# Two-layer hybrid trunk with experts: the last four weight units of layer 1 queue behind the experts' rows, the output gates move to ScalarE's queue, each spread gate has its own count

**Profile.** The page is one execution under the profiler, slowest core; times in us unless marked ns, Lnnn a source line. Parts: engine busy times, 40 slices in busy tenths (PEclk is TensorE's granted clock), DMA queues, the critical chain, the costliest instruction groups (busy, mean ns, idle before and its releaser), DMA issues. The chain is left out here.

```text
span 1692.5 us, 19564 instructions
## 1 busy us (share of the span) xinstructions
PE 1369.9 (81%) x8144; PEld 755.0 (45%) x8144; DVE 517.3 (31%) x999; ACT 280.9 (17%) x690; POOL 201.2 (12%) x221
## 2 busy tenths in 40 slices
PE   5899988858977789777828978997798778977783
PEld 3544544444544454444404446654444444544441
DVE  0161223462312222222213365525222212322223
ACT  1122324221100010000012213412010000100001
POOL 0020010101210111111001141000111111110100
PEclk9899999878999999999968988998899999999996
DMA  9626658868999999999991122016699999999993
GB/s 340 253 102 210 222 186 317 325 236 306 423 424 424 424 425 423 425 422 424 391 368 54 63 100 52 1 29 252 273 422 425 424 424 425 422 425 424 424 395 135
DMA packets 113185, 517.79 MB, mean 306 GB/s; under 512 B 37280, under 2 KB 43104, under 8 KB 88520
## 3 DMA queue, kind: packets, MB, share of 16 engines
q1 hardware_dynamic: 85800, 494.66, 72.4%
q0 software_dynamic: 10752, 13.48, 2.3%
q10 hardware_dynamic: 16544, 8.38, 1.7%
HBM read 514.26 MB, written 23.15 MB: 318 GB/s over the span
## 5 line engine op out<-in xcount | busy, mean ns | idle before, releaser
L2371 PE MATMUL ps<-ring,e_xT 128*64 128x256 f32 x3968 | 480.2, 395 | 105.8 <-DMA ring<-in_moe_w_gate 53.0
L2371 PEld LDWEIGHTS ps<-ring,e_xT 128*64 128x64 f32 x3968 | 295.8, 137 | 310.7 <-issue 106.0
L2385 PE MATMUL ps<-ring,e_hidT 128*64 128x512 f32 x992 | 226.5, 597 | 43.9 <-DMA ring<-in_moe_w_down 43.4
L2429 POOL DMA_INDIRECT expert_rows<-e_y,table x64 | 64.7, 1011 | 767.2 <-DVE e_y L2544 767.2
L2385 PEld LDWEIGHTS ps<-ring,e_hidT 128*64 128x64 f32 x992 | 74.8, 136 | 155.5 <-issue 108.1
L2544 DVE COPY e_y<-ps 128x512 f32<-128x512 f32 x64 | 44.3, 692 | 299.6 <-PE ps L2385 299.6
L1126 PE MATMUL ps<-ring,hT 128*128 128x512 f32 (+1 forms) x288 | 120.9, 576 | 5.0 <-ACT hT L337 5.0
L2552 DVE RECIPROCAL e_sig<-e_sig 128x256 f32<-128x256 f32 x64 | 112.2, 1753 | 2.2
L2550 DVE TENSOR_SCALAR e_sig<-e_sig 128x256 f32<-128x256 f32 x64 | 18.9, 295 | 303.9 <-ACT e_sig L2511 303.9
L2511 ACT ACTIVATE e_sig<-ps 128x256 f32<-128x256 f32 x64 | 24.6, 384 | 523.8 <-PE ps L2371 523.8
L1126 PEld LDWEIGHTS ps<-ring,hT 128*128 128x128 f32 x288 | 54.9, 195 | 62.4 <-issue 55.2
(11 more groups left out here) (333 smaller groups left out, 1235.7 us busy)
## 6 DMA issues: line engine op xcount, KB each, us to landing
ring<-in_moe_w_gate SPq DMA_DIRECT2D x62, 2048.0 KB, 26.8
ring<-in_moe_w_up SPq DMA_DIRECT2D x62, 2048.0 KB, 26.9
ring<-in_moe_w_down SPq DMA_DIRECT2D x62, 2048.0 KB, 27.0
ring<-in_ada_w SPq DMA_DIRECT2D x24, 2048.0 KB, 12.0
ring<-in_even_w_in SPq DMA_DIRECT2D x5, 2048.0 KB, 18.6
ring<-in_odd_w_in SPq DMA_DIRECT2D x3, 2048.0 KB, 27.0
ring<-in_even_w_out SPq DMA_DIRECT2D x2, 2048.0 KB, 12.7
held<-in_moe_w_gate SPq DMA_DIRECT2D x2, 2048.0 KB, 9.0
```

Of the source, the lines that this page charges most:

```text
L2371: ins = nc.tensor.matmul(T.ps[f * BLK:(f + 1) * BLK, bank, 0:FF // 2].rearrange("p (q b) -> p q b", b=2), mine, weights[:, c, f], start=(c ...
L2385: ins = nc.tensor.matmul(T.ps[n * BLK:(n + 1) * BLK, bank, :], mine, weights[:, j, n * HALF:(n + 1) * HALF], start=(j == 0), stop=(j == FC ...
L2429: nc.gpsimd.indirect_dma_start(out=T.y_dram, out_offset=plan.targets(done), in_=y[:, done % 2, :], in_offset=None, bounds_check=4 * TOK - ...
```

**Timings so far.**

| what | before |
|---|---|
| time, median of 2 runs | 1694.57 us (1693.25 to 1695.89) |
| profiled execution, its own time | 1694.3 us |
| its span in the trace | 1692.5 us |
| TensorE (PE) busy | 1369.9 us (81%) |
| VectorE (DVE) busy | 517.3 us (31%) |
| ScalarE (ACT) busy | 280.9 us (17%) |
| GpSimd (POOL) busy | 201.2 us (12%) |
| HBM over the span | 318 GB/s |

**Computes.**

```python
def trunk_layer(x, l, mod, P, cache):
    sh1, sc1, g1, sh2, sc2, g2 = mod
    h = rmsnorm(x, P['norm1_g'][l]) * (1 + sc1) + sh1
    if l % 2 == 0:
        out, new = even_mixer(h, l // 2, P, cache)
    else:
        out, new = odd_mixer(h, l // 2, P, cache)
    x = x + g1 * out
    h = rmsnorm(x, P['norm2_g'][l]) * (1 + sc2) + sh2
    x = x + g2 * hier_moe(h, l, P)
    return x, new

def hier_moe(h, l, P):
    # top 1 of 4 groups, top 2 of its 8 experts, weights from the two softmaxes
    ...
    y = moe_experts(xt, expert_id, weight, P['moe_w_gate'][l], P['moe_w_up'][l], P['moe_w_down'][l])

# of moe_experts, for the tokens xb that chose expert e:
    (jax.nn.silu(xb @ w_gate[e]) * (xb @ w_up[e])) @ w_down[e]
```

**Patch.**

`LATER = 4` takes the last four loads (two units of layer 1's input projection, two of its output projection) out of the expert stage of layer 0 and issues them in `stage_odd`, after the experts' rows and the stage's small loads. In `stage_output` the two gate rows are loaded by ScalarE at its start, and no longer by SyncE. In `Combine`, each of the four spread gates counts by itself, and VectorE waits for the one that it reads.

```diff
+LATER = 4
...
@@ stage_output
         @block.sync
         def _(sp):
-            for g in range(2):
-                sp.dma_start(gate[:, g, :], spread(T.mod_dram[l, g, 2 * D:3 * D])).then_inc(gate_in[g].sem, gate_in[g].adds(16))
             with nc.allow_non_contiguous_dma(reason="the router's narrow weights"):
...
         @block.scalar
         def _(act):
+            for g in range(2):
+                act.dma_start(gate[:, g, :], spread(T.mod_dram[l, g, 2 * D:3 * D])).then_inc(gate_in[g].sem, gate_in[g].adds(16))
             turns.copy_out(act, nc.scalar.copy, 0)
...
@@ Combine.spread_gate
         for g in range(2):
             for n in range(2):
-                ins = T.nc.tensor.matmul(T.ps[:, self.banks[g][n], :], T.c("ident", 2)[:, g:g + 1].broadcast_to([2, P]),
-                                         self.gate_row[:, n * HALF:(n + 1) * HALF], start=True, stop=True)
-        ins.then_inc(self.gate_spread.sem, self.gate_spread.adds(1))
+                T.nc.tensor.matmul(T.ps[:, self.banks[g][n], :], T.c("ident", 2)[:, g:g + 1].broadcast_to([2, P]),
+                                   self.gate_row[:, n * HALF:(n + 1) * HALF], start=True, stop=True).then_inc(
+                                       self.gate_spread.sem, self.gate_spread.adds(1))
...
@@ Combine.add
-            if t == 0 and a == 0:
-                dve.wait_ge(self.gate_spread.sem, self.gate_spread.at(1))
+            if t < 2:
+                dve.wait_ge(self.gate_spread.sem, self.gate_spread.at(2 * t + a + 1))
...
@@ stage_odd, SyncE, after combine.load(sp) and eleven small loads
-            T.load_ahead(sp, units[0], units[-1] + 1)
+            T.load_ahead(sp, units[0] - LATER, units[-1] + 1)
...
@@ stage_experts, SyncE
-            T.load_ahead(sp, first, first + N_RING_UNITS)
+            T.load_ahead(sp, first, first + N_RING_UNITS - (LATER if l == 0 else 0))
```

**Predicted.** The prediction took one DMA queue, served in order, to bound the kernel where layer 1 begins. Its terms, 17.8 + 3.2 + 0.3 = 21.3 off 1694.6, gave 1673.3; it forecast 1674 us, range 1668 to 1684.

**After the run.** Change in run time: -1.1%.

| what | before | after |
|---|---|---|
| time, median of 2 runs | 1694.57 us (1693.25 to 1695.89) | 1676.43 us (1674.47 to 1678.38) |
| ratio after to before | | 0.9888, 95% interval 0.9871 to 0.9904 |
| profiled execution, its own time | 1694.3 us | 1678.38 us |
| its span in the trace | 1692.5 us | 1676.5 us |

The kernel is 18.1 us faster, 1.1%; the interval of the ratio makes that 16.3 to 21.9 us. The profiled execution of after was the slower of its two runs, so the spans differ by 16.0 us only.

The account below looks back on a forecast made before the run.

Parts of the forecast that it names:

- the first term: Start of layer 1: moving four units from in front of the rows starts the first gated multiplication 17.8 us sooner.
- the undisturbed stretch: End of layer 1's experts, no weights behind: last store to first multiplication takes 6.52 + 5.72 = 12.24 us without the 3.25.
- two weight units left in front: Start of layer 1: the two remaining units should have landed by the time the rows are asked for.
- The four moved units: Layer 1: they have the DMA engines' idle time, are needed over 40 us later, and should cost nothing.
- The forecast's way to a slower kernel: Layer 1's input projection: four held-back units land late, about 19.8 us for 8 MB, plus contention; about 1697 us.
- One count per spread gate at the end: End of the kernel: one count per spread gate removes 3.25 us more, entered in the sum as 3.2.
- The gates over ScalarE's queue: Layer 0's output stage: gives at most 0.5 us, entered as 0.3, and nothing in layer 1.

**Why the prediction was right, and where its sum was off.**

The forecast was 1674 us (1668 to 1684), a gain of 21.3 us made of three terms: 17.8 at the start of layer 1, 3.2 at the end of the kernel, 0.3 in layer 0's output stage. It took 1676.43 us, 18.1 us less than before. The interval of that gain, 16.3 to 21.9 us, holds the forecast too, so what the sum had wrong is read from the traces. In the two profiled executions 21.3 less 2.0 (size of the first term), 0.9 (the clock), 0.8 (the rest of layer 1) and 1.5 us (scatter ahead of the change) leaves 16.1, and their spans differ by 16.0.

**Main cause: the experts' rows no longer stand behind four weight units.** In the kernel before, SyncE handed out the last weight units of layer 1 until 862.73 and only at 864.00 asked for the gate row and the experts' rows. They stood behind four units that nothing needed yet (2048, 1664, 2048 and 2048 KB, 7808 KB in all). At 864 the first of these was just landing, and the other three, 5760 KB, were still to come; at the 405 GB/s that the engines moved from 864.0 to 875.4 that is an estimated 14.6 us. DMA issues of the kernel before from 852 to 862 (transfer, queue, operation, count, KB each, median us to landing), its request for the first rows, and ScalarE's first weighing, the multiplication by the first expert's weight:

```profile
ring<-in_odd_w_out SPq DMA_DIRECT2D x2, 2048.0 KB, 18.4
ring<-in_odd_w_in SPq DMA_DIRECT2D x1, 1664.0 KB, 19.4
expert_rows<-e_y,table POOLq DMA_INDIRECT x1, 6.3
...
odd_nat_area<-expert_rows SPq DMA_DIRECT2D x2, 512.0 KB, 16.3
...
880.35 0.72 ACT L1647 ACTIVATE odd_nat_area<-odd_nat_area,weights 128x512 f32<-128x512 f32 x1 [33.21 <-DMA odd_nat_area<-expert_rows]
```

And the first rows of the kernel after:

```profile
odd_nat_area<-expert_rows SPq DMA_DIRECT2D x2, 512.0 KB, 4.2
```

That first weighing came 27.6 us after layer 0's last expert store; after the change it comes 12.7 us after it. Of these 14.9 us, 2.7 come from asking sooner (8.6 us after the store in place of 11.3), and 12.2 from the rows' way through the queue (first weighing 4.1 us after the gate row is asked for in place of 16.3). With the load order alone changed, the kernel took 1683.6 us, 11.5 us less than the 1695.1 of the kernel before, measured beside it. With the old order of loads, but the rows on ScalarE's queue beside the weights, it took 1690.4 us, 4.7 us less: the place in the queue is only a part of the cost, the bytes still to be moved are the other. The mechanism was forecast, and it holds.

**The size of that term was 2 us too large.** I took the undisturbed stretch from layer 1's end (12.24 us from last store to first gated multiplication) as the model for layer 0's end, and so 17.8 us of gain. Measured: 14.23 us, a gain of 15.8. The step that failed is that the two weight units left in front "should have landed by the time the rows are asked for" and so cost nothing. They had landed, near 860 for a request at 862.77, but the last store landed beside them after 5.6 us, against 3.5 in layer 1, and the stage can't end before that (ScalarE waits for that store at the stage's end). With all six units moved it landed after 3.5 us and the request went out 6.7 us after the store in place of 8.6.

**The four moved units made nothing wait,** as forecast. In after TensorE starts the input products with no wait on weights. The forecast's way to a slower kernel, which had them land late for 19.8 us, did not come; with six units moved a first trace of it shows, a wait of 1.01 us. (The 19.8 us price four full units; they hold 7808 KB, which is 18.9 us at 424 GB/s.)

**One count per spread gate at the end: forecast 3.25 us, measured 3.3** (15.49 to 12.15 us from last store to first multiplication). What the sum had inside its first term without a name is that the counts are worth almost as much a second time. With the loads moved and the old single count, the first multiplication of layer 1 waits 3.27 us for the last spread gate; in the kernel before, where the rows came last, it waited 0.94. In the traces the loads alone bring the first multiplication 12.7 us forward, the counts alone 0.9, together 13.6, and the whole change 15.8: the rest is the 2.3 us by which that wait is longer once the rows are early. The times agree (counts alone 4.2 us, 1690.9 us; loads alone 11.5; the whole change 18.1), but their intervals are wider than this gap. The parts of the change are not independent. Why a late count costs that much is in the same traces: spreading the gates takes TensorE 7.19 us, at a granted clock of 0.50 in the kernel before.

**The gates over ScalarE's queue: forecast at most 0.5 us, and no gain is shown.** From the first product to the last update of x, layer 0's output stage took 25.1 us before and 24.9 after. But with the gates still on SyncE's queue it took 25.1, 25.2 and 24.9 us in three other kernels, and with them on ScalarE's queue and six loads moved 25.9. VectorE still waits 6.46 us for the gate row, while TensorE runs its products without a break. No kernel had this part of the change alone.

**Not forecast: the clock.** TensorE falls to half clock (granted 0.50, 1.2 GHz) while it waits for the gate row, 24.3 us in before and 11.6 in after: after its last expert product the granted clock is 0.51 from 855 to 857 in before, and 0.79 from 855 to 857 and 0.50 from 857 to 859 in after. Its first input products still run at that clock, and in after for longer. Windows of the kernel before over its first products (columns: window, its length, busy us and instructions of PE, PEld, DVE, ACT, POOL, granted clock, DMA share, GB/s):

```profile
900.90:902.90 2.00, 2.00 (x4) 0.95 (x4) 1.37 (x4) 0.68 (x2) 0.00 (x0) 0.52 0.04 8
902.90:904.90 2.00, 2.00 (x6) 0.81 (x5) 0.00 (x0) 0.00 (x0) 0.00 (x0) 1.00 0.00 0
```

The same of the kernel after:

```profile
886.50:890.30 3.80, 3.80 (x7) 1.73 (x6) 1.37 (x4) 0.72 (x3) 0.00 (x0) 0.50 1.07 381
890.30:892.30 2.00, 2.00 (x6) 0.78 (x5) 0.00 (x0) 0.00 (x0) 0.00 (x0) 1.00 1.04 403
```

About 1.8 us more at 1.2 GHz in place of 2.4 cost half of that: the lead of after shrinks from 14.36 us at the first product to 13.44 at the copies behind the first products. Another 0.8 us of the lead goes by the end of layer 1, in a stretch whose length over six profiled kernels scatters from 301.6 to 304.0 us (first input product to layer 1's first expert; the clock's part is in it). The kernel with the counts alone, which moves no weight load and runs only 2.4 us of it at half clock at its start, also has 304.0 there, so this part is not shown to belong to the change.

**What to carry to other kernels.**

When a stage begins with a small load that everything waits for, look at what the stage before has already put into that queue and when each of those bytes is needed. Prefetches that are not needed for 40 us belong behind the urgent load, but keep in front what the next products need at once: four units moved made nothing wait, six began to starve TensorE (a wait of 1.0 us). A wait that ends just before another (0.94 us here) is worth its full length (3.3 us) once the other one is removed, so price the two together.

**What the runs showed of the hardware.**

- A GpSimd scatter to DRAM lands later with weights in flight: after 3.5 us with none (3.0 to 3.6 in layer 1 of the six traces), 5.6 with the last of the weight units in flight, 6.3 in the kernel before with a full queue. A block that ends on that landing pays it.
- Two queues of different engines share the bandwidth. With rows on ScalarE's queue beside weights on SyncE's, tiles of 512 KB arrived every 3.6 to 4.1 us while the engines moved 384 to 403 GB/s in all; in the kernel after, with nothing beside them but small loads, every 1.35 us.
- After the idle time at the start of layer 1, TensorE ran the first 1.4 to 4.3 us of its input products at a granted clock of 0.50: 1.4 to 2.4 us in the three kernels where they start 45 to 48 us after the last expert store, 3.8 to 4.3 us in the three where they start 32 to 35 us after it. Within each group the earliest is not always the longest, and why it differs is open.
